# One transfer of 3 MB for each expert step's weights in a hybrid decoder trunk

**Profile.** One profiled execution on the slowest core, in us unless ns is written; L12 is line 12 of the kernel. 1 busy time (PEld: TensorE's weight loads), 2 busy tenths in 40 slices (PEclk: granted clock), 3 DMA queues, 4 the chain that ended last, 5 costly groups with the idle time before them and its releaser, 6 DMA issues.

```text
span 1724.9 us, 24753 instructions
## 1 busy us (share of the span) xinstructions
PE 1643.7 (95%) x10288; PEld 1417.9 (82%) x10288; DVE 1281.6 (74%) x1471; ACT 899.5 (52%) x1017; POOL 29.5 (2%) x39
## 2 busy tenths in 40 slices
PE   5989999999999999999999999999999999999995
PEld 5988988599998998879887888888888888888884
DVE  3676844665788887355557888898888889888883
ACT  4644010345444442134456776767767676776762
POOL 0000000000000000000000000000000000000000
PEclk8999999999999999999999999999999999999998
DMA  5442010264355638845336998999999998999960
GB/s 205 147 147 98 1 50 1 88 278 173 145 182 199 206 110 226 278 184 206 149 147 288 379 358 341 371 354 367 356 357 356 362 368 349 367 345 365 357 260 26
DMA packets 38949, 411.61 MB, mean 239 GB/s; under 512 B 5168, under 2 KB 5168, under 8 KB 9520
## 3 DMA queue, kind: packets, MB, share of 16 engines
q1 hardware_dynamic: 33712, 390.74, 59.3%
q0 software_dynamic: 3968, 14.16, 2.6%
q10 hardware_dynamic: 1152, 5.06, 0.8%
HBM read 398.41 MB, written 11.53 MB: 238 GB/s over the span
## 4 chain that ended last, share of the span: by engine, by line
PE 80%; DVE 11%; ACT 4%; DMA 3%; issue 2%; POOL 0%; DVEq 0%; ACTq 0%; POOLq 0%
PE ps L1228 20%; PE ps L1230 20%; PE ps L1229 19%; PE ps L1243 3%; DMA s_w<-arena 3%; PE ps L1290 3%; DVE arena L2358 2%; PE ps L1388 1%; PE ps L1406 1%; PE ps L1557 1%; PE ps L1949 1%; PE ps L1399 1%; PE ps L1503 1%; PE ps L1924 1%; DVE ring_rounded L2352 1%
## 5 line engine op out<-in xcount | busy, mean ns | idle before, releaser
L2694 DVE TENSOR_TENSOR ring_rounded<-ring,arena_rounded 128x2048 fp32r<-128x2048 f32 x132 | 301.6, 2286 | 44.0 <-ACT arena_rounded L1139 44.0
L1229 PE MATMUL ps<-ring_rounded,arena_rounded 128*128 128x512 f32 x704 | 277.3, 394 | 0.0
L1139 ACT ACTIVATE arena_rounded<-ring 128x2048 fp32r<-128x2048 f32 x132 | 252.0, 1909 | 0.0
L1228 PE MATMUL ps<-arena_rounded 128*128 128x512 f32 (+1 forms) x664 | 229.8, 346 | 3.6 <-DVE h_rounded L2316 2.7
L1230 PE MATMUL ps<-arena_rounded,ring_rounded 128*128 128x256 f32 x720 | 203.5, 283 | 0.0
L1229 PEld LDWEIGHTS ps<-ring_rounded,arena_rounded 128*128 128x128 f32 x704 | 132.4, 188 | 29.6
L1191 ACT ACTIVATE arena<-ps 128x256 f32<-128x256 f32 x88 | 33.8, 385 | 227.8 <-PE ps L1230 201.9
L1228 PEld LDWEIGHTS ps<-arena_rounded 128*128 128x128 f32 x664 | 125.8, 189 | 18.4 <-issue 3.2
L1229 PE MATMUL ps<-ring_rounded,h_rounded 128*128 128x512 f32 x352 | 139.3, 396 | 0.0
L1230 PE MATMUL ps<-arena_rounded,memn_rounded 128*128 128x512 f32 x352 | 138.5, 393 | 0.0
L1230 PEld LDWEIGHTS ps<-arena_rounded,ring_rounded 128*128 128x128 f32 x720 | 136.5, 190 | 0.0
(11 more groups left out here) (429 smaller groups left out, 3881.8 us busy)
## 6 DMA issues: line engine op xcount, KB each, us to landing
ring<-moe_dram SPq DMA_DIRECT2D x88, 2048.0 KB, 7.7
ring<-moe_dram SPq DMA_DIRECT2D x88, 1024.0 KB, 7.4
ring<-dense_dram SPq DMA_DIRECT2D x31, 2048.0 KB, 8.0
ring<-ffn_dram SPq DMA_DIRECT2D x11, 3072.0 KB, 11.6
s_w<-arena POOLq DMA_DIRECT2D x16, 512.0 KB, 10.8
ring<-s_w SPq DMA_DIRECT2D x4, 2048.0 KB, 12.7
ring<-s_k SPq DMA_DIRECT2D x32, 128.0 KB, 18.8
x<-x_dram ACTq DMA_DIRECT2D x1, 1024.0 KB, 4.9
```

The source lines that it names most:

```text
L1139: act.activation(high_part, words, ACT.Copy).then_inc(S("weights_high"), 1)
L1228: pe.matmul(out, rows, high_part, start=start, stop=False, skip_group_check=True)
L1229: pe.matmul(out, rows, low_part, start=False, stop=False, skip_group_check=True)
L2694: dve.tensor_tensor(rest, words, in_float32(high_part), ALU.subtract).then_inc(S("weights_low"), 1)
```

**Timings so far.**

| | before |
|---|---|
| median of 3 runs | 1727.08 us |
| the profiled execution: its own time | 1726.67 us |
| its span in the trace | 1724.9 us |
| TensorE matmul busy | 1643.7 us (95%) |
| VectorE busy | 1281.6 us (74%) |
| ScalarE busy | 899.5 us (52%) |
| moved by DMA | 411.61 MB, 239 GB/s |
| mean granted TensorE clock | 0.983 of full speed |

**Task.**

```python
def moe_swiglu(h, router, w13, w2):
    ...
    gates = jnp.einsum('nk,nke->ne', top_w, jax.nn.one_hot(top_i, N_EXPERTS, dtype=jnp.float32))
    out = jnp.zeros(t.shape, jnp.float32)
    for e in range(N_EXPERTS):
        out = out + gates[:, e:e + 1] * swiglu(t, w13[e], w2[e]).astype(jnp.float32)
    return out.astype(h.dtype).reshape(bsz, seq, dm)

def swiglu(t, w13, w2):
    gate, up = jnp.split(t @ w13, 2, axis=-1)
    return (jax.nn.silu(gate) * up) @ w2
```

**Change tried.** The sync engine issues one transfer of a step's three parts, in place of one of 2 MB (parts 0 and 1) and one of 1 MB (part 2). It issues it once part 2 of the step four before has been used. ScalarE has one semaphore a slot to wait for, ahead of part 0.

```diff
             def expert_weights(rnd):
 
-                def load(s, sem, at, words, part):
-                    t, slot = s % MOE_STEPS, s % RING
+                for t in range(MOE_STEPS):
+                    s = MOE_STEPS * rnd + t
+                    slot = s % RING
                     if s >= RING:
-                        sp.wait_ge(*used(s - RING, part))
-                    elif part == 1:
+                        sp.wait_ge(*used(s - RING, 2))
+                    else:
                         sp.wait_ge(*is_filled(("q1_01", "q1_11", "xo1_01", "xo1_11")[slot]))
-                    sp.dma_start(ring[:, slot, at:at + words], A["moe"][t // STEPS, t % STEPS, :, at:at + words])\
-                      .then_inc(S(f"{sem}{slot}_filled"), 16)
-
-                for t, s, _, _ in iterations(rnd):
-                    if t < MOE_STEPS:
-                        load(s, "slot", 0, DENSE, 1)
-                    if t >= 2:
-                        load(s - 2, "w2_", DENSE, SLOT - DENSE, 2)
+                    sp.dma_start(ring[:, slot, :], A["moe"][t // STEPS, t % STEPS, :, :]).then_inc(S(f"slot{slot}_filled"), 16)
...
                 if part == 0:
                     act.wait_ge(S(f"slot{slot}_filled"), 16 * (first_use[slot] + fills))
-                if part == 2:
-                    act.wait_ge(S(f"w2_{slot}_filled"), 16 * fills)
```

**Outcome.** The edit cost 66.0% of the run time.

The changed kernel took 2864.76 us, the median of 4 runs (2862.75 to 2871.83), against 1727.32 us before, likewise of 4 runs. The ratio is 1.6596, with a 95% interval of 1.6567 to 1.6625. In its profiled execution the span is 2864.5 us, and the mean granted clock fell from 0.983 to 0.812.

The account below looks back on a forecast made before the run. The prediction took a serial loop through transfer, rounding, rests, `down` and hand-overs to bound the expert stage: 22.2 us against 8.59 in 84 steps, 1143 us more, so 2870 us, with 2680 to 3030 us in 8 cases of 10.

Parts of the forecast that it names:

- TensorE sets the pace before the change: Expert stage before the change: TensorE busy for all of the window at full clock, 8.59 us from turn to turn.
- A serial loop once per step: Expert stage after the change: transfer, rounding, rests, hidden rest, `down` and next transfer in series, 20.3 to 21.9 us per step.
- The products with parts 0 and 1 (`up`) hide in the transfer: TensorE in the expert stage: `up` of step s-1, 5.6 us, runs during the transfer; TensorE idles over half of each step.
- Transfer of 10 to 11.6 us: Loop term: 3 MB of weights from issue to landing; 11.6 us is the time of the dense part's 3 MB transfers.
- Rounding 1.90, rests 4.58, hidden rest 0.42: Loop terms in us: rounding of the weights, two rests on VectorE, then the rest of the hidden values.
- Some 0.6 us for handing over: Loop term: hand-overs within one step's loop, some 0.6 us in all.
- `down` 2.80 us, or 2.8 more at 1.2 GHz: Loop term on TensorE: 2.80 us; at 1.2 GHz 2.8 us more, a loop of 23.1 to 24.7 us, with 22.2 likeliest.
- 84 x (22.2 - 8.59) = 1143 us: Added time over the 84 expert steps with such a predecessor, each going from 8.59 to 22.2 us.
- Fewer transfers save nothing: Transfer issue: halving the number of transfers saves nothing, as the issuing is off the path.
- The forecast's way to no loss: Lists misread: ScalarE wants weights two rounds after issue, 17 us, covering the transfer; 1727 us; within 0.2% had chance 0.02.

**Why the prediction was right.**

The kernel became 1137 us slower because weights for step s are now requested only at the end of `down(s - 4)` (the products of step s - 4 with `w2`), in the very round in which ScalarE's list asks for them ahead of the copy of the hidden values. `down(s - 3)` waits for that copy, and it releases the next transfer, so every step pays one whole transfer and everything behind it: 22.45 us from one request to the next, where a step took 8.85 us before. With the late release alone, two transfers kept, the kernel took 2646.6 us; with both the merging and the late release, but the copy of the hidden values moved ahead of the rounding, it took 2065.5 us. The first shows that the release makes 919 us of the loss and the merging 218 us, because 3 MB land 2.6 us later than 2 MB; the second shows that the order within the lists turns a late transfer into a loop of one step, and that this order accounts for 799 us of the 1137. In the kernel before, whose transfers are requested early, the same move saves nothing: it took 1736.6 us.

The forecast was 2870 us (2680 to 3030): a loop of 22.2 us in each of the 84 steps whose ring slot an earlier step had used, where a step took 8.59. The measurement was 2864.8 us. Step by step:

- TensorE sets the pace before the change. Right: it waited for nothing in the expert stage, and afterwards its waits there (935.3 us) and its slower products (204.7 us) make up the growth of the span (1139.6 us).
- A serial loop once per step, out of the program order of the lists. Right: the chain of waits shows 3 MB, rounding, two rests, hidden rest, `down`, next transfer, in that order. In 7 of the 83 periods the scatter of an expert's output comes in ahead of `down`, which the forecast had left out; they take 24.8 us, the other 76 take 22.2.
- The products with parts 0 and 1 (`up`) hide in the transfer, and TensorE idles over half of each step. Right: in one step `up` ended at 1910.4 us and the transfer landed at 1914.7, and the waits come to 935.3 us, half of the 83 periods.
- Transfer of 10 to 11.6 us. It took 10.2 us, near the lower end. The 11.6 us of the dense part's 3 MB transfers did not carry over (they take 11.5 in the kernel after, too); what makes those longer was not looked into. The Trainium skill, page "DMA: Bandwidth & Descriptors", section on the anatomy of one DMA, gives a fit of 2.0 us plus the bytes at 436 GB/s, for transfers issued from GpSimd, where these come from the sync engine. By that fit 3.146 MB would take an estimated 9.2 us, 1.0 us below the measured time, and 2 MB an estimated 6.8 us, where they took 7.6.
- Rounding 1.90, rests 4.58, hidden rest 0.42. In one step of the chain they are 1.92, 4.41 (3.90 and a gap of 0.51 till the second rest is done) and 0.43. Right.
- Some 0.6 us for handing over. Too much: beside the gap just counted, the hand-overs of that step are 0.10 us.
- `down` 2.80 us, or 2.8 more at 1.2 GHz, and a middle value taken as the clock might not always fall. The clock fell in every step (the shortest `down` took 4.38 us, against 3.06 at full clock), but `down` often ended at full clock: it took 5.17 us on average in the 76 periods without a scatter, and 5.5 where it stayed low throughout. With idle TensorE time filled by unused products, steps with `down` at 3.06 us took 20.3 us and the kernel 2746.7 us, so this term is real. With the transfer at its measured 10.2 us, the forecast of 22.2 had 1.7 us in it for the clock; it was about 2.4, and the 0.5 us too much for the hand-overs made up for most of that.
- 84 x (22.2 - 8.59) = 1143 us. The loop took 22.24 us in the steps without a scatter and 22.45 over all. The mean step before took 8.85, as the one step that was read is among the shortest: the turns of the kernel before lie 8.6 to 9.8 us apart in nearly all steps. Both were about 0.25 us low and cancel: 84 x (22.45 - 8.85) = 1142 us, against 1137 measured.
- Fewer transfers save nothing. Nothing showed a saving: with both transfers of a step issued late the time is explained by the landing of the first alone, 84 x 2.61 us.

So the mechanism held. That the total came out within 6 us is partly luck, as the middle value for the clock had no measured basis and three terms that were off cancel. The forecast's way to no loss, that ScalarE wants the weights only two rounds after their request, did not occur.

**What to carry to other kernels.**

Before merging transfers, ask which reader of the buffer finishes last and how far ahead of that moment the new contents are first wanted: the merged transfer gets the latest release and the earliest need. Then follow each engine's list from the wait for the transfer to the instruction that releases the next; if it closes within one step, the step costs the sum of the loop, whatever each engine's busy share says. Look also for work that stands behind a wait in an in-order list without needing it: here moving a copy of 0.36 us ahead of such a wait took 799 us off the changed kernel.

**What the runs showed that was not expected.**

- The clock fell even where TensorE was busy most of the time. With the hidden copy moved it was busy 24.12 of the 30 us of this window, with one wait of 5.9 us, and the mean granted clock was 0.89:

```profile
1740.00:1770.00 30.00, 24.12 (x96) 19.11 (x96) 21.90 (x16) 16.41 (x16) 0.00 (x0) 0.89 0.58 221
```

- Added products can shorten a kernel: 6924 more of them, all unused, took 118 us off the changed kernel by keeping the clock up. The same idea with 76 products ahead of each `down` took off only 23 us: once an expert they stood in the path, and the clock still fell in 30 of 83 steps.
- Two transfers issued one right behind the other did not share the queue evenly: the first 2 MB landed after 7.6 us, as early as the 2 MB transfers of the kernel before (7.7), and the 1 MB behind them 9.6 us after their own issue.
